# Low parts of split weights placed 192 bytes past a multiple of 256, high parts 64 past one

## What was changed

The list of tiles that are placed one after the other in each partition gets other gaps (`shift`, in float32 elements of 4 bytes) between the split weights. Every other tile of the list is a multiple of 256 bytes long. The high parts stay 64 bytes past a multiple of 256, the low parts go from 64 to 192 past one; `xl` stays at a multiple of 256, and `sqh`, which follows the list, goes from 64 to 192 past one. The list grows by 640 bytes in each partition. No instruction is added, removed or reordered.

```diff
         for n, shape in [(f"{n}{i}", [P, 256]) for i in (0, 1) for n in ("fh", "fl")] + \
                         [("yh", [P, PLAIN]), ("yl", [P, KT, T]), ("shift0", [P, 16])] + \
-                        [(f"{n}{i}", [P, 1024]) for i in (0, 1) for n in ("dhi", "dlo")] + \
-                        [("shift1", [P, 48]), ("xl", [P, PLAIN]), ("shift2", [P, 16])] + \
-                        [(f"{n}{i}", [P, 2048]) for i in (0, 1) for n in ("whi", "wlo")]:
+                        [("dhi0", [P, 1024]), ("shift1", [P, 32]), ("dlo0", [P, 1024]), ("shift2", [P, 32])] + \
+                        [("dhi1", [P, 1024]), ("shift3", [P, 32]), ("dlo1", [P, 1024]), ("shift4", [P, 16])] + \
+                        [("xl", [P, PLAIN]), ("shift5", [P, 16])] + \
+                        [("whi0", [P, 2048]), ("shift6", [P, 32]), ("wlo0", [P, 2048]), ("shift7", [P, 32])] + \
+                        [("whi1", [P, 2048]), ("shift8", [P, 32]), ("wlo1", [P, 2048])]:
```

## What the kernel has to compute

```python
def swiglu(h, w_gate, w_up, w_down):
    return (jax.nn.silu(h @ w_gate) * (h @ w_up)) @ w_down

def even_layer(...):
    sh_m, sc_m, g_m, sh_f, sc_f, g_f = ada_modulation(c, ada_w, ada_b)
    h = modulate(rms_norm(x, mix_norm), sh_m, sc_m)
    u = h @ w_in
    ...
    y = jnp.concatenate([y_a, y_b], axis=-1) @ w_out
    x = x + g_m[:, None, :] * y
    hf = modulate(rms_norm(x, ffn_norm), sh_f, sc_f)
    return x + g_f[:, None, :] * swiglu(hf, ffn_w_gate, ffn_w_up, ffn_w_down)

def odd_layer(...):          # as above with u = h @ w_qkv and a stick-breaking attention
    ...

def second_block(x, c, ...):
    x = even_layer(x, c, ...)
    return odd_layer(x, c, ...)
```

## Where the time went without the edit

| | before |
|---|---|
| time, median of 3 runs | 1457.74 us (1450.86 to 1459.92) |
| profiled execution: its own time / its span | 1450.0 us / 1448.2 us |
| TensorE matmul busy | 1329.8 us (92%) |
| TensorE weight load busy | 1002.3 us (69%) |
| VectorE busy | 991.9 us (68%) |
| ScalarE busy | 504.3 us (35%) |
| granted TensorE clock | 0.998 |
| chain that ended last: gate and up matmuls (L2531) / down matmuls (L2546) | 14% / 7% of the span |

### Its profile

The page is one execution under the profiler, slowest core; times in us unless marked ns, Lnnn a source line. Parts: engine busy times, 40 slices in busy tenths (PEclk is TensorE's granted clock), DMA queues, the critical chain, the costliest instruction groups (busy, mean ns, idle before and its releaser), DMA issues.

```text
span 1448.2 us, 20294 instructions
## 1 busy us (share of the span) xinstructions
PE 1329.8 (92%) x7640; PEld 1002.3 (69%) x7640; DVE 991.9 (68%) x1771; ACT 504.3 (35%) x876; POOL 575.1 (40%) x620
## 2 busy tenths in 40 slices
PE   9999999998887788777887899999999999999998
PEld 8788985544442223222332399999999998899998
DVE  5998889948575675958555468688887557465554
ACT  2222222130212113221211175544445667544442
POOL 2420277777777777777777301022221000000000
PEclk9999999999999999999999999999999999999999
DMA  9967999999999999999999856599884442255540
GB/s 384 356 238 277 381 412 418 418 419 420 420 419 421 419 420 419 419 420 419 419 420 420 343 205 250 188 359 331 323 305 144 179 172 88 88 219 187 204 174 29
DMA packets 114220, 454.15 MB, mean 314 GB/s; under 512 B 12064, under 2 KB 29616, under 8 KB 101088
## 3 DMA queue, kind: packets, MB, share of 16 engines
q0 software_dynamic: 81616, 297.84, 51.2%
q1 hardware_dynamic: 32528, 155.31, 28.8%
HBM read 452.06 MB, written 1.05 MB: 313 GB/s over the span
## 4 chain that ended last, share of the span: by engine, by line
PE 54%; POOL 15%; DMA 15%; issue 7%; DVE 6%; ACT 2%; SPq 0%; DVEq 0%; ACTq 0%
POOL arena L681 15%; PE psum L2531 14%; PE psum L2114 8%; DMA arena<-v_d,arena 7%; PE psum L2546 7%; PE psum L2414 6%; DMA arena<-u_d,arena 6%; PE psum L2046 3%; DMA arena<-w_ada 2%; PE psum L2254 2%; PE psum L2062 2%; DVE wlo L1270 1%; PE psum L2147 1%; PE psum L2351 1%; PE psum L2174 1%
## 5 line engine op out<-in xcount | busy, mean ns | idle before, releaser
L2414 PE MATMUL psum<-arena 128*128 128x512 f32 x888 | 433.7, 615 | 93.8 <-DMA arena<-v_d,arena 91.1
L1624 DVE CUSTOM_DVE_ANT_0 arena<-arena,psum 128x1024 f32<-128x1024 f32 x227 | 273.3, 1219 | 171.2 <-DMA arena<-u_d,arena 170.5
L2414 PEld LDWEIGHTS psum<-arena 128*128 128x128 f32 x888 | 153.8, 190 | 331.8 <-DMA arena<-v_d,arena 208.0
L681 POOL DMA_INDIRECT arena<-u_d,arena x227 | 214.8, 946 | 93.2 <-issue 57.0
L681 POOL DMA_INDIRECT arena<-v_d,arena x231 | 218.9, 948 | 70.4 <-issue 58.2
L1270 DVE TENSOR_TENSOR wlo<-ring,whi 128x2048 fp32r<-128x2048 f32 x68 | 155.8, 2291 | 79.9 <-ACT whi L757 79.8
L2531 PE MATMUL psum<-xh,whi 128*128 128x256 f32 x672 | 189.2, 281 | 0.9 <-DVE wlo L1270 0.5
L2531 PE MATMUL psum<-xh,wlo 128*128 128x256 f32 x672 | 186.4, 277 | 0.0
L2531 PE MATMUL psum<-yl,whi 128*128 128x256 f32 x672 | 186.4, 277 | 0.0
L938 ACT ACTIVATE arena<-ident,arena 128x128 f32<-128x128 f32 x247 | 83.8, 391 | 233.9 <-PE psum L2414 118.0
L757 ACT ACTIVATE whi<-ring 128x2048 fp32r<-128x2048 f32 x66 | 125.8, 1906 | 18.7 <-PE psum L2114 14.3
(11 more groups left out here) (348 smaller groups left out, 2397.6 us busy)
## 6 DMA issues: line engine op xcount, KB each, us to landing
ring<-w_ffn SPq DMA_DIRECT2D x44, 1536.0 KB, 6.9
second<-w_ada POOLq DMA_DIRECT2D x64, 384.0 KB, 6.2
arena<-w_ada SPq DMA_DIRECT2D x50, 384.0 KB, 8.0
ring<-w_inproj SPq DMA_DIRECT2D x14, 1024.0 KB, 9.5
ring<-w_qkv SPq DMA_DIRECT2D x12, 1024.0 KB, 4.8
ring<-w_l0in SPq DMA_DIRECT2D x10, 1024.0 KB, 6.2
arena<-w_peerq SPq DMA_DIRECT2D x7, 1024.0 KB, 9.7
sq<-w_ada SPq DMA_DIRECT2D x14, 384.0 KB, 8.1
```

What stands on the lines that cost most here:

```text
L681: g.indirect_dma_start(row_buffer(kind, n), None, u_d if kind == "u" else v_d, bass.IndirectOffsetOnAxis(S["idx"][:, n // SLOTS, n % SLOTS ...
L1624: v.tensor_tensor_reduce(row, row, xrow[n // SLOTS], 1.0, 0.0, ALU.mult, ALU.add, S["act"][:, n // SLOTS, n % SLOTS:n % SLOTS + 1]).then_i ...
L2414: ins = t.matmul(vacc[tt][:, at], S["diag"][:, c % DIAGS, :], row[:, at], start=(n % SLOTS == 0), stop=(n == LAST_PE[tt]))
```

## Measured

Run time went down by 0.54%.

| | before | after |
|---|---|---|
| time, median of 8 runs | 1457.8 us (1449.06 to 1459.92) | 1447.11 us (1445.48 to 1449.90) |
| ratio | 1 | 0.9946, 95% interval 0.9925 to 0.9966 |
| profiled execution: its own time / its span | 1450.0 / 1448.2 us | 1448.87 / 1447.0 us |
| granted TensorE clock | 0.998 | 0.994 |

The kernel became faster by 0.5 to 0.7 per cent: the medians alone give a ratio of 0.9927, which lies within the interval of the 0.9946 in the table. The spread shrank with it: six of the eight times before lie from 1457.46 to 1459.92 us and two at 1449.06 and 1450.86 us, while all eight after lie within 4.4 us. The trace of before (1450.0 us) is one of a short execution, so the spans of the two traces stand only 1.2 us apart and cannot by themselves show most of the 10.7 us between the medians.

The account below looks back on a forecast made before the run. The prediction took TensorE to set the end where the moved tiles are used. Its terms (2.4 us gained, 13.8 us lost, 20.5 us gained) were alternatives, not summed; it forecast no change beyond the spread, 1456 us, range 1441 to 1468.

Parts of the forecast that it names:

- No instruction changes, so only the pace of an engine can move the time: Whole kernel: only addresses move, so only a different pace of TensorE, ScalarE or VectorE could change the time.
- the slack it argued for: VectorE idle 1.39 us before a 2.29 us low part, so a pass some per cent longer or shorter stays hidden.
- If a start address cost anything in this state, one would look for it between the three kinds of product: Gate and up matmuls: mean durations of 281, 277 and 277 ns gave no contrast that speaks for 192.
- Two paces 4.5 ns apart, and address alone does not choose between them: Output projections: 117.8 ns per matmul in the first layer, 113.3 ns in the second, with the same tiles and addresses.
- The slow stretches of the first layer are worth 2.4 us: First layer: 528 slow matmuls brought to the fast pace would give 2.4 us.
- Likeliest is no change beyond the spread, 1456 us: Whole kernel: no change beyond the earlier runs' 1450.86 to 1459.92 us; 1456 us likeliest.
- the largest chance: Whole kernel: a time within 1% of before, given chance 0.76.
- At the other side, mixed residues put the SwiGLUs on the slow pace, 1471 us: SwiGLUs: 3072 matmuls 4.5 ns slower add 13.8 us, giving 1471 us; slower by over 1% had chance 0.12.

## Afterwards

### Why the prediction was right in its range and wrong in its likeliest case

The main cause: TensorE has two paces for these split matmuls, 113.3 and 117.8 ns from start to start, and the residues of the weight tiles (their start addresses modulo 256 bytes) decide whether the slow one can last. The traces show it in the unbroken runs of 40 or more matmuls that load split weights, with no step above 130 ns. With high and low weights both at 64 such a run mostly settled within a few steps and kept its pace to the next break (a wait, or other matmuls in between): in three traces of the unchanged kernel 28 runs were slow throughout, 32 were quick after four steps at most, and two changed their pace on the way. With low parts at 192 and high parts at 64 all 24 turned quick within eight steps. The longest run, 1486 steps of the second SwiGLU, weighs most: from its first to its last down matmul that SwiGLU took 168.6 us quick and 175.2 us slow. With high and low both at 192 it was slow throughout and the kernel took 1459.6 us; with the old addresses and one tiny copy ahead of that SwiGLU an execution of 1454.7 us was slow there too.

- **"No instruction changes, so only the pace of an engine can move the time": held.** VectorE's low part took 2.29 us before and after, with 1.39 and 1.38 us of idle time ahead of it; the gain is in TensorE's pace. The forecast read 0.9 us as TensorE's wait for low parts of gate and up. The row gives 0.9 us for all idle time ahead of that group and puts 0.5 us of it down to the low part; the slack it argued for is there with either.
- **"If a start address cost anything in this state, one would look for it between the three kinds of product": this step failed.** The kinds differ no more after (281, 276 and 276 ns) than before (281, 277 and 277 ns). In a slow SwiGLU all three kinds step at 117 to 119 ns, though only one of them uses the low weights: the address acts on the pace of the whole run.
- **"Two paces 4.5 ns apart, and address alone does not choose between them": held for the old addresses.** Three traces of the unchanged kernel had 566, 567 and 91 slow steps in the first layer's projections. What the forecast did not see is that the addresses decide whether the slow pace can end before the next break. In the kernel where only the down weights had differing residues, slow gate and up matmuls ran straight into down matmuls seven times, and these turned quick every time; in the three traces of the unchanged kernel they stayed slow 18 times of 18.
- **"The slow stretches of the first layer are worth 2.4 us": about right, but the larger terms were left out.** Those 528 matmuls won 2.15 us. Stage by stage the two traces give 1.9 us up to the first SwiGLU's down matmuls, 1.3 us to the end of that SwiGLU and 1.1 us from there to the second, 4.3 us in all. The largest term was put at nothing: the second SwiGLU was taken to be at 113.3 ns because the trace had it so. That trace took 1450.0 us where the median was 1457.7 us, and the difference stood in the table. Where that SwiGLU runs at 117.8 ns it is 6.6 us longer. 4.3 and 6.6 us make 10.9, against 10.7 us between the medians of 1457.8 and 1447.1 us. This sum is an estimate, and that it comes so close is in part luck: no long execution of the unchanged kernel was traced, its two other traces take 605.4 and 603.6 us from the first split matmul to the end where this one took 605.9, and the time ahead of that matmul scatters by 3 us.
- **"Likeliest is no change beyond the spread, 1456 us": failed by the terms left out.** The ratio is 0.9946 (0.9925 to 0.9966), and the median after, 1447.1 us, lies below all eight times before. It is in the stated range, and the change is within 1% as the largest chance had it, but no term of the forecast led there, so that is luck as far as the mechanism goes. By the estimate above the gain was mostly the removal of the upper part of that spread. How large it looks depends on how often before is long: it took over 1454 us 6 times of 8, 1 of 22, 10 of 17 and 13 of 21 in four sets of runs. With only the 2048-column weights moved the ratio was 0.9982, in the set with one long time.
- **"At the other side, mixed residues put the SwiGLUs on the slow pace, 1471 us": did not happen here.** The reverse went some way: with high at 192 and low at 64 part of the first SwiGLU ran at 119 ns, from its first to its last down matmul it took 183.5 us against 180.9 to 181.5 in the traces of the unchanged kernel, and the kernel took 1452.7 us.

The Trainium skill, "SBUF — State Buffer", section "A bandwidth-pool intuition that's wrong (but worth ruling out)", gives TensorE's weight loads a read port of their own beside that of the moving operand. Start addresses matter here all the same: the same 48 matmuls took 5.44 us with low parts at 192 and high parts at 64, and 5.65 us with both at 192. No run here shows what part the ports have in it.

What stays open: why low parts at 192 with high parts at 64 bring the 113.3 ns back, why the reverse does it less well, and why both at 192 ran slow more often than both at 64. No run here shows what in the engine keeps the pace. The long executions of the wholly unchanged kernel were never caught in a trace; the copy ahead of the second SwiGLU is the nearest.

### What to carry to other kernels

Where the medians of the runs and the profiled execution differ by more than the effect at stake, ask which execution the trace is of before reading a stage from it. Two groups of times in one program can come, as here, from a pace of TensorE that is settled after a break and lasts; compare the same group of matmuls in several traces. A gap between tiles adds no instruction and is quickly tried. Try the reverse and equal shifts too, since here the first brought nothing and the second made the kernel slower.

### What the hardware showed that was not expected

- The pace of back-to-back matmuls lasts: at the same addresses the second SwiGLU had 1531 steps at 117.8 ns in one execution, with one tiny copy ahead of it, and 1482 at 113.3 ns in another without, at granted clocks of 0.996 and 0.997.
- All three kinds of product are slow or quick together (steps of 117 to 119 ns for each), though only one of three uses the low weights.
- Where the split weights are the moving operand and the activations are loaded, the new addresses won almost nothing. For the same 48 matmuls the chain has, before and then after:

```profile
1185.05 5.92 PE psum L2147 x48
```

```profile
1184.13 5.88 PE psum L2149 x48
```
